# Mixture-of-experts routing from the raw residual, with the 1/rms of each token applied to logits, picks and gates

**Trace summary.** One profiled execution on the slowest core, in us unless ns is written; L12 is line 12 of the kernel. 1 busy time (PEld: TensorE's weight loads), 2 busy tenths in 40 slices (PEclk: granted clock), 3 DMA queues, 4 the chain that ended last, 5 costly groups with the idle time before them and its releaser, 6 DMA issues.

```text
span 1898.6 us, 27392 instructions
## 1 busy us (share of the span) xinstructions
PE 1812.3 (95%) x11304; PEld 1441.9 (76%) x11304; DVE 900.8 (47%) x1120; ACT 698.2 (37%) x829; POOL 166.8 (9%) x83
## 2 busy tenths in 40 slices
PE   6997879999999998999999999999999999999998
PEld 4973744554544546999987889998999898999997
DVE  4325421111111116766676576567656655566554
ACT  3424210000000005444534554455445555355443
POOL 0110000000000000111000111111111000211110
PEclk8999889999999999999989999999999999999999
DMA  9329649999999995655635155555555554345550
GB/s 338 111 89 362 242 188 421 421 422 422 422 422 422 422 421 201 196 190 181 201 124 165 63 200 182 178 198 195 182 179 209 189 175 169 134 160 196 177 193 29
DMA packets 192157, 445.63 MB, mean 235 GB/s; under 512 B 9189, under 2 KB 140638, under 8 KB 164166
## 3 DMA queue, kind: packets, MB, share of 16 engines
q1 hardware_dynamic: 188736, 437.84, 62.8%
q10 hardware_dynamic: 2918, 4.46, 0.7%
q0 software_dynamic: 416, 2.09, 0.3%
HBM read 443.29 MB, written 1.06 MB: 234 GB/s over the span
## 4 chain that ended last, share of the span: by engine, by line
PE 88%; DVE 6%; ACT 2%; issue 1%; DMA 1%; POOL 0%; ACTq 0%; DVEq 0%
PE wk L734 16%; PE wk L1124 12%; PE wk L736 8%; PE acc L706 6%; PE acc L707 6%; PE acc L708 6%; PE wk L1144 6%; PE wk L1088 3%; PE wk L706 3%; PE acc L1104 3%; PE wk L708 3%; PE wk L707 3%; PE wk L785 2%; PE wk L786 2%; DVE w_lo L536 1%
## 5 line engine op out<-in xcount | busy, mean ns | idle before, releaser
L536 DVE TENSOR_TENSOR w_lo<-ring,w_hi 128x2048 fp32r<-128x2048 f32 x197 | 450.5, 2290 | 285.8 <-ACT w_hi L527 285.6
L734 PE MATMUL wk<-h_both,w_hi 128*128 128x512 f32 x1344 | 476.4, 398 | 2.7 <-DVE gated L2262 2.4
L527 ACT ACTIVATE w_hi<-ring 128x2048 fp32r<-128x2048 f32 x198 | 377.1, 1906 | 211.8 <-PE acc L708 126.6
L736 PE MATMUL wk<-h_both,w_lo 128*128 128x256 f32 x1344 | 377.4, 281 | 0.0
L734 PEld LDWEIGHTS wk<-h_both,w_hi 128*128 128x128 f32 x1344 | 252.6, 188 | 64.3 <-DVE w_lo L536 3.2
L706 PE MATMUL acc<-hid_hi,w_hi 128*128 128x256 f32 x896 | 255.1, 285 | 4.0 <-POOL hid_lo L1893 4.0
L707 PE MATMUL acc<-hid_lo,w_hi 128*128 128x256 f32 x896 | 254.2, 284 | 0.0
L708 PE MATMUL acc<-hid_hi,w_lo 128*128 128x256 f32 x896 | 254.0, 284 | 0.0
L736 PEld LDWEIGHTS wk<-h_both,w_lo 128*128 128x128 f32 x1344 | 254.0, 189 | 0.0
L1893 POOL TENSOR_TENSOR hid_lo<-gated,hid_hi 128x512 fp32r<-128x512 f32 x44 | 124.4, 2827 | 1172.1 <-ACT hid_hi L1713 1172.1
L706 PEld LDWEIGHTS acc<-hid_hi,w_hi 128*128 128x128 f32 x896 | 172.2, 192 | 6.5 <-issue 4.5
(11 more groups left out here) (355 smaller groups left out, 2466.1 us busy)
## 6 DMA issues: line engine op xcount, KB each, us to landing
ring<-in_ffn_w_in_dram SPq DMA_DIRECT2D x88, 1024.0 KB, 5.1
ring<-in_w_gate_dram SPq DMA_DIRECT2D x64, 1024.0 KB, 13.7
ex_ring<-in_w_up_dram SPq DMA_DIRECT2D x64, 1024.0 KB, 17.0
ring<-in_ffn_w_out_dram SPq DMA_DIRECT2D x44, 1024.0 KB, 4.9
ex_ring<-in_w_down_dram SPq DMA_DIRECT2D x32, 1024.0 KB, 13.5
arena<-in_w_down_dram SPq DMA_DIRECT2D x32, 1024.0 KB, 12.6
ring<-in_w_ada_dram SPq DMA_DIRECT2D x24, 1024.0 KB, 7.0
ring<-in_b_w_in_dram SPq DMA_DIRECT2D x24, 1024.0 KB, 5.1
```

The costliest lines, as they stand in the source:

```text
L527: nc.scalar.activation(w_hi[:, v % SPLIT, 0:n], ring[:, u % RING, 0:n], ACT.Copy).then_inc(w_hi_ready, 1)
L536: eng.tensor_tensor(w_lo[:, v % SPLIT, 0:n], ring[:, u % RING, 0:n], w_hi[:, v % SPLIT, 0:n].bitcast(F32), ALU.subtract).then_inc(w_lo_rea ...
L734: mm(banks[:, m, :], wh[:, k, f], h_both[:, k, :, :], start=k == 0, stop=False, skip_group_check=True)
L736: last = mm(banks[:, m, T:2 * T], wl[:, k, f], h_hi[:, k, :], start=False, stop=k == KT - 1, skip_group_check=True)
```

**Timings so far.**

| | before |
| --- | --- |
| median of 3 runs | 1901.33 us (1900.37 to 1901.47) |
| profiled execution | 1900.38 us, span 1898.6 us |
| TensorE matmul (PE) busy | 1812.3 us, 95% |
| VectorE (DVE) busy | 900.8 us, 47% |
| ScalarE (ACT) busy | 698.2 us, 37% |
| mean DMA rate | 235 GB/s |
| chain that ended last | PE 88%, DVE 6%, ACT 2%, issue 1%, DMA 1% |

**Task.**

```python
xl = xl + gt1 * (mix_l @ w_out[l])
h2l = modulate(rms_norm(xl, g_ffn_norm[l]), sh2, sc2)          # norm * gain * (1 + sc2) + sh2
xl = xl + gt2 * hier_moe(h2l, w_router_group, b_router_group, w_router_expert, b_router_expert, w_gate, w_up, w_down)

def hier_moe(h, ...):
    g_logits = h @ w_rg + b_rg                                  # 4 groups
    grp = argmax(g_logits); p_grp = softmax(g_logits)[grp]
    e_in = (h @ w_re + b_re).reshape(t, 4, 8)[grp]              # 8 experts of that group
    top_val, top_idx = top_k(e_in, 2)
    gate = p_grp * softmax(top_val)
    # out[token] = sum over its two experts of gate * ((silu(h @ w_gate[e]) * (h @ w_up[e])) @ w_down[e])
```

**Modification.** The router multiplies the raw residual by weights that carry the gain, and the logits are then multiplied by the 1/rms of each token on the vector engine, with the shift's part added as a bias row. The rows that are transposed and gathered are the raw ones: the picks carry 1/rms, the copy out of PSUM applies gain and shift per feature, and the gates carry the mean square. Sums of squares are made as one column per token tile. Router products and squares of the first six of eight feature tiles are issued before the last residual update. Both token tiles share one chain of vector instructions. The first pair's second gather goes to another PSUM bank; the check for overflow moves behind the first picks. The fallback for overflowing experts (left out here) makes its own norm.

```diff
@@ -1048,27 +1063,42 @@
             pe.wait_ge(mix_lo_ready, 2)
             for a in range(3):
                 project3(accf[:, a * 512:(a + 1) * 512], part[a], ks=range(4), opens=False).then_inc(unit_done, 1)
+            pe.wait_ge(rt_side, 1)
+            mm(wk[:, 2, 64:100], ones, rt_sum, start=True, stop=True)
+            mm(wk[:, 2, 128:136], blk_a.rearrange("p k j -> p (k j)"), within, start=True, stop=True)
+            mm(wk[:, 2, 136:144], blk_s.rearrange("p k j -> p (k j)"), within, start=True, stop=True).then_inc(rt_side, 1)
             project3(accf[:, 1536:2048], split(U_OUT + 3)).then_inc(unit_done, 1)
-            norm(2, 0)
-
-
-            pe.wait_ge(h_shifted, 2)
-            pe.wait_ge(side_in, 16 * N_SIDE)
+            def router(ks):
+                for k in ks:
+                    for t in range(TT):
+                        last = mm(wk[:, 1, 64 * t:64 * t + 36], xT[:, k, t * P:(t + 1) * P], wra[:, k, :],
+                                  start=(k == 0 and t == 0), stop=(k == KT - 1), skip_group_check=True)
+                return last
+            pe.wait_ge(resid_ready, 3)
+            router(range(6))
+            pe.wait_ge(sq_part, 1)
+            pe.wait_ge(rt_side, 3)
             for t in range(TT):
-                o = wk[:, 1, 64 * t:64 * t + 36]
-                for k in range(KT):
-                    mm(o, hT[:, k, t * P:(t + 1) * P], wrt[:, k, :], start=(k == 0), stop=False)
-                last = mm(o, ones[0:1, :], brt[0:1, :], start=False, stop=True)
-            last.then_inc(rt_ps, 1)
+                mm(wk[:, 2, t:t + 1], sq_some[:, t * P:(t + 1) * P], ones[:, 0:1], start=(t == 0), stop=False,
+                   skip_group_check=True)
+            pe.wait_ge(sq_ready, 12)
+            for k in (6, 7):
+                for t in range(TT):
+                    last = mm(wk[:, 2, t:t + 1], scr[:, k * T + t * P:k * T + (t + 1) * P], ones[:, 0:1], start=False,
+                              stop=(k == 7), skip_group_check=True)
+            last.then_inc(ss_ready, 1)
+            pe.wait_ge(resid_ready, 4)
+            router((6, 7)).then_inc(rt_ps, 1)
             for t in range(TT):
                 for k in range(KT):
                     last = nc.tensor.transpose(accf[:, t * D + k * P:t * D + (k + 1) * P],
-                                               hT[:, k, t * P:(t + 1) * P], ident)
-            last.then_inc(h2_ps, 1)
-
-            pe.wait_ge(rt_g, 1)
-            chosen = [rt[:, 80 * t:80 * t + NE] for t in range(TT)]
+                                               xT[:, k, t * P:(t + 1) * P], ident)
+                last.then_inc(h2_ps, 1)
+            pe.wait_ge(rt_mask, 1)
+            chosen = [mask[:, t, :] for t in range(TT)]
             mm(wk[:, 3, 0:NE], before, chosen[0], start=True, stop=True)
             mm(wk[:, 3, NE:2 * NE], ones, chosen[0], start=True, stop=False)
             mm(wk[:, 3, NE:2 * NE], before, chosen[1], start=False, stop=True)
...
@@ -1078,14 +1108,17 @@
             def gather(p, i, half):
-                if half:
+                b = 1
+                if half and p == 0:
+                    b = 2
+                elif half:
                     n = 2 * p + 1
                     pe.wait_ge(xg_ready, n if i is None else i * 4 + n)
                 else:
                     pe.wait_ge(pick_ready, p + 1 if i is None else i * 2 + (p + 1))
                 for q in range(4):
                     for t in range(TT):
-                        last = mm(wk[:, 1, q * P:(q + 1) * P], h2[:, t, 4 * half + q, :], pick_at[:, t, :],
+                        last = mm(wk[:, b, q * P:(q + 1) * P], h2[:, t, 4 * half + q, :], pick_at[:, t, :],
                                   start=(t == 0), stop=(t == TT - 1))
                 last.then_inc(xg_ps, 1)
...
@@ -1113,10 +1146,12 @@
                     for j in range(2):
                         pe.wait_ge(ex_in[2 * s + j], at(16 * (p + 1), 16))
-                pe.wait_ge(xg_ready, at(2 * p + 2, 2))
+                pe.wait_ge(xg_ready, at(2 * p + 1, 2))
                 pe.wait_ge(spread_ready, at(p + 1))
                 for s in range(4):
                     both_in(s)
+                    if s == 1:
+                        pe.wait_ge(xg_ready, at(2 * p + 2, 2))
                     for q in range(4):
                         k = 4 * (s % 2) + q
                         for j in range(2):
...
@@ -1151,10 +1186,10 @@
                         gather(p + 1, i, 1)
                         turn_pick()
             pe.wait_ge(h2_ready, 2)
+            gather(0, None, 0)
+            turn_pick()
+            gather(0, None, 1)
             pe.wait_ge(rank_ready, 1)
-            gather(0, None, 0)
-            gather(0, None, 1)
-            turn_pick()
             expert_pairs(pe, expert_pair)
             pe.wait_ge(y_ready, 2 * NP)
             scatter(NP - 1)
...
@@ -1640,28 +1680,35 @@
             split_high(11)
-            norm(2, xT, 0, (resid_ready, 0, 1))
-            act.wait_ge(mod_ready, 2)
-            shift(1, hT, 0, 24)
-            act.wait_ge(rt_ps, 1)
-            A(lg, wk[:, 1, 0:128].rearrange("p (t n) -> p t n", t=2)[:, :, 0:36], ACT.Copy).then_inc(rt_sb, 1)
-            act.wait_ge(h2_ps, 1)
-            A(h2[:, 0, :, :], accf[:, 0:D].rearrange("p (q k) -> p k q", k=KT), ACT.Copy).then_inc(h2_ready, 1)
-            act.wait_ge(rt_max, 1)
-            for t in range(TT):
-
-                A(rt[:, 400 + 4 * t:404 + 4 * t], lg[:, t, 0:4], ACT.Exp, bias=rt[:, 336 + t:337 + t],
-                  accum_out=rt[:, 338 + t:339 + t])
-                A(rt[:, 80 * t + 40:80 * t + 72], rt[:, 80 * t:80 * t + 32], ACT.Exp, bias=rt[:, 340 + t:341 + t])
-                last = A(rt[:, 342 + t:343 + t], rt[:, 321 + 8 * t:322 + 8 * t], ACT.Exp, bias=rt[:, 340 + t:341 + t])
-            last.then_inc(rt_exp, 1)
+            for c in range(3):
+                square(2, xT, c, (resid_ready, 0, 1))
+            act.wait_ge(rt_side, 2)
+            A(bias_rt, wk[:, 2, 64:100], ACT.Copy)
+            A(arena[:, 7048:7064], wk[:, 2, 128:144], ACT.Copy).then_inc(rt_side, 1)
+            square(2, xT, 3, (resid_ready, 0, 1))
+            act.wait_ge(ss_ready, 3)
+            A(std_col, wk[:, 2, 0:2], ACT.Sqrt, bias=eps_col, scale=1.0 / D).then_inc(std_ready, 1)
+            A(rt[:, 316:317], eps_col, ACT.Exp)
+            def rows_of(t):
+                act.wait_ge(h2_ps, t + 1)
+                A(h2[:, t, :, :], accf[:, t * D:(t + 1) * D].rearrange("p (q k) -> p k q", k=KT),
+                  ACT.Copy).then_inc(h2_ready, 1)
+            rows_of(0)
+            act.wait_ge(rt_exp, 1)
+            A(raised, less, ACT.Exp).then_inc(rt_exp, 1)
+            rows_of(1)
             def gathered(p, i, half):
                 n = 2 * p + half + 1
                 act.wait_ge(xg_ps, n if i is None else i * 4 + n)
-                A(xg[:, p % 2, 4 * half:4 * half + 4, :].rearrange("p k s -> p (k s)"), wk[:, 1, :],
-                  ACT.Copy).then_inc(xg_ready, 1)
+                b = 2 if half and p == 0 else 1
+                for q in range(4):
+                    n = 4 * half + q
+                    last = A(xg[:, p % 2, n, :], wk[:, b, q * P:(q + 1) * P], ACT.Identity, bias=s_own[:, n:n + 1],
+                             scale=a_own[:, n:n + 1])
+                last.then_inc(xg_ready, 1)
             def expert_pair(p, i):
                 def at(v, n=1):
...
@@ -2083,7 +2140,23 @@
             V.tensor_tensor(h_lo[:, 0:4, :], mixT[:, 0:4, :], h_hi[:, 0:4, :].bitcast(F32),
                             ALU.subtract).then_inc(mix_lo_ready, 1)
             dve.wait_ge(mod_ready, 2)
+            dve.wait_ge(side_in, 16 * N_SIDE)
+            over_n = lambda v: v.rearrange("p (k o) -> p k o", o=1)
+            sh2 = mod[:, 24:32, 0:1]
+            V.tensor_tensor(wra, wrt, over_n(a_ffn).to_broadcast([P, KT, 36]), ALU.mult)
+            V.tensor_tensor(blk_a, blocks.rearrange("p (o j) -> p o j", o=1).to_broadcast([P, KT, 16]),
+                            over_n(a_ffn).to_broadcast([P, KT, 16]), ALU.mult)
+            V.tensor_tensor(blk_s, blocks.rearrange("p (o j) -> p o j", o=1).to_broadcast([P, KT, 16]),
+                            sh2.to_broadcast([P, KT, 16]), ALU.mult)
+            link(V.tensor_tensor(wsh, wrt, sh2.to_broadcast([P, KT, 36]), ALU.mult))
+            link(V.tensor_reduce(out=rt_sum, in_=wsh.rearrange("p k n -> p n k"), op=ALU.add, axis=AX_X))
+            V.tensor_tensor(rt_sum[0:1, :], rt_sum[0:1, :], brt[0:1, :], ALU.add).then_inc(rt_side, 1)
             for a in range(4):
+                if a == 3:
+                    dve.wait_ge(sq_ready, 11)
+                    link(V.tensor_tensor(sq_some, scr[:, 0:2 * T], scr[:, 2 * T:4 * T], ALU.add))
+                    link(V.tensor_tensor(sq_some, sq_some, scr[:, 4 * T:6 * T], ALU.add))
+                    V.tensor_tensor(sq_some[:, 0:T], sq_some[:, 0:T], sq_some[:, T:2 * T], ALU.add).then_inc(sq_part, 1)
```

(159 more changed lines are left out.)

**Outcome.** The edit saved 1.0% of the run time.

The changed kernel takes 1880.53 us (four runs, 1877.44 to 1882.05) against 1901.15 us (four runs, 1900.37 to 1901.47): a ratio of 0.9897, 95% interval 0.9882 to 0.9912, or 20.6 us less.

What follows compares the result with a forecast made beforehand. The prediction took DMA transfers to bound the experts. Shorter routing would gain 15.7 us at the slow clock, up to 23 at the transfer cap; taking 20.5 gave 1880.8 us, range 1876.5 to 1887.5.

Steps and rivals of the forecast that it cites:

- Norm, scale and shift leave the path, 9.7 us: Between last projection and first expert product: norm, scale and shift (217.62 to 227.34) leave the path, saving 9.7 us.
- Router products and sums: After the projection: router products stay (two tiles of 3.63 and bias), sums add about 2.6 us; last logits at 228.5.
- The vector chain hides under the transposes, 3.2 us: After the logits: the joined vector chain, some 15 instructions near 0.2, takes 3.2 us, hidden under the transposes.
- The clock mostly stays up: In the routing: TensorE gaps shrink from over 6 us to 1 to 2; if clock holds, first expert product near 234.
- Ranks, picks and both gathers: Before the first expert product, at the slow clock: 2.5 us for ranking, 1.3 for picks, 8.6 for both gathers.
- The experts are bound by transfers, and about 24 us can be won: Expert stage: DMA binds at 422 GB/s; first transfers could end near 238, so about 24 us can be won.
- The cap of 23 us: At the first expert product: with the clock staying up, the gain is capped by the transfers at 23 us.
- The sum: Whole routing: gain between 15.7 us at the slow clock and 23 at the transfer cap, taken as 20.5.
- 15.7 us (slow clock): Routing with TensorE at the slow clock throughout: first expert product near 244.6, a gain of 15.7 us.
- Rival: four evictions for one in every pair: Expert pairs: evictions push each of 15 pairs 0.8 us past its transfers; no gain kept, near 1913; chance slower 0.03.

**Why the prediction was right.**

The prediction said 1880.8 us, and 1880.5 was measured. The main cause is the one it named, the shorter way from the last projection to the first expert product: 17.7 us instead of 42.7 in the profiled execution, after which the experts take 463.2 us in both kernels, so that their end comes 24.65 us earlier. Two parts of the change make most of it, and each was shown by undoing it alone. With norm, scale and shift put back ahead of the router products and all else changed, the kernel took 1891.4 us, 10.8 us more. With the old picks put back (one token tile after the other, exponentials after the row copy, ranks behind the finished gates) and all else changed, it took 1887.9 us, beside 1899.3 us of the kernel before on that chip; the gain left is 11.5 us, so the picks are worth 9.2. By the medians these are 20.0 of the 20.6 us. By the traces the way to the first product is then 30.7 and 26.4 us, 13.0 and 8.7 more, of 25.0. Where the 3.3 us left come from is not shown: the new order of the gathers and of the overflow check was not undone alone, and two traces of the same routing differ by 2.2 us.

Step by step:

- **Norm, scale and shift leave the path, 9.7 us.** Right: put back, they took 9.7 us again (218.77 to 228.49).
- **Router products and sums.** The prediction first added up the routing at the slow clock, with the last logits at 228.5 us; its own terms (217.62, 1 of side products, 8.3 of router products with bias, 2.6 of sums) make 229.5. The logits were there at 222.97, since these products ran at a clock of 1.00 almost to their end and took 4.9 us. With nothing but a pause of 6.2 us ahead of them they took 9.6 us at 0.50, and the kernel took 1892.7 us, 12.1 us more. That the clock is part of the gain is so shown: the pause cost itself and about as much again behind it.
- **The vector chain hides under the transposes, 3.2 us.** Right: 3.5 us from the first read of the logits to the end of the mask (223.09 to 226.59), while the transposes ran to about 226.4. What the prediction did not name is what it replaced: 10.0 us from logits to ranks before, in which the row copy and the table load on the scalar engine (1.28 us) ended the wait. With the old picks back it was 9.9 us. The Trainium skill, page "ScalarE activation tables: per-element evaluation and per-set limits", section "What a function is on this engine", gives 1283 ns for the change between two sets; the trace agrees.
- **The clock mostly stays up.** Only in part. It fell to 0.50 at about 222.7 us and again for most of the first gather, which took 3.56 us where the second took 1.89. In another trace of the same routing (of a run whose edit acted only among the experts) it stayed at 0.50 from 224 to 236 us, and the way to the first product was 19.9 us. The reason given, that gaps of only 1 to 2 us are left, did not hold: at 222.7 TensorE had no gap behind it at all, and the second fall, at about 229.6 us, came within a pause of about 2 us. Ranks, picks and both gathers, put at 12.4 us at the slow clock, took 9.2, and 10.5 in the other trace.
- **The experts are bound by transfers, and about 24 us can be won.** This step was wrong. The trace of before has the transfer engines at a share of 1.01 and TensorE busy for 380.00 of 380 us, and the prediction read only the first. In the changed kernel TensorE needs 29.3 us a pair (262.76 to 292.08) and waits for no transfer there. With seven eighths of one product of each pair left out, about 45 us of TensorE in the stage, the stage shrank by 4.2 us only and TensorE waited 25.6 us for transfers: they are the next limit, close behind. The cap of 23 us did not hold either: the profiled execution moved the first product, and the end of the experts with it, by 24.6 us. Nor do the 24 and 23 come out of the prediction's own figures, in which the first transfers end near 238 us and the first expert product starts at 260.35, 22.4 us later.
- **The sum.** It was put between 15.7 us (slow clock) and 23 (cap) and taken as 20.5. The parts did not come out so: the profiled execution won 24.65 us at the end of the experts and gave 1.75 back in the dense layers, a term that the sum did not have, which leaves 22.9; the median of the runs won 20.6. Of the 1.75, 1.6 were lost to the clock in one stretch of the second block: the same products took 15.97 us at a mean granted clock of 0.68, and 14.33 at 0.76 before. The median is 3.1 us above the profiled execution, and this too goes with the clock: the second trace of the same routing is 2.2 us longer at the slow clock, and the two shorter of the four runs had a mean granted clock of 0.982, the two longer 0.979. Those longer runs were not traced, so where they lost the time is argued.
- **Rival: four evictions for one in every pair.** The strongest way to the other side was that the copies out of PSUM, now four instructions for one, push a pair past its transfers by 0.8 us. They do cost more: four of 128 columns took 1.50 us where one of 512 took 0.61. But they never reach the chain, and a pair takes 29.3 us in both kernels. The Trainium skill, page "ScalarE: Activation LUTs", section "What ACT_TABLE_LOAD costs", has a pointer for scale or bias add about 93 ns each; an estimate from its figures is 480 ns for 128 columns, and the trace has 457.

So the range was met with the right first cause and the right terms for norm and picks, and with a wrong reading of what comes after them. That reading happened to do no harm, because a stage paced by TensorE passes on a head start just as one paced by transfers does. That the point came within 0.3 us is luck: the logits came 5.5 us earlier than the slow-clock sum had them, the cap that held the sum down did not hold, and what the clock took back in the dense layers and in the longer runs was in no term.

**What to carry to other kernels.**

A serial chain ahead of a long stage can be paid twice when TensorE pauses in it: here a pause of 6.2 us, put in with nothing else changed, made the kernel 12.1 us slower, because the products behind it ran at half the clock. A row scale like 1/rms commutes with a product over the features, so products can start on raw data while the scale is made beside them; that, and taking table loads and exponentials out of the way to the one result that the next engine waits for (here the mask), was worth 9 to 11 us each. Where both a transfer share and an engine's busy time read 100%, look at the waits of each before naming the limit, or take work from one and see whether the stage gets shorter.

**What the runs showed of the hardware that was not expected.**

The granted clock fell from 1.00 to 0.50 with no pause of TensorE before it. In the changed kernel it fell at about 222.7 us; from the end of the projection on (217.9) the engine had run, back to back, products with 36 moving columns and sums with one, 44 records in 4.9 us, with weight loads as long as the products (both busy for 2.00 of 2.00 us from 220 to 222 us). The change did not bring this about: in the second block, in products with 8 moving columns, the clock fell in the same way in both kernels, at about 945.6 us before and 919.0 us now, with TensorE busy for 2.00 of 2.00 us on either side. In the kernel before, and with the inserted pause, it fell while TensorE stood without matmuls, at about 225 and 224 us. The Trainium skill, page "TensorE: Matmul & The Clock Gate", section "Part 1: The HAM clock gate (the "warmup" mystery)", says that the default state is throttled and that activity releases the throttle, with two states; the traces agree on two levels, 0.50 (1.2 GHz) and 1.00 (2.4 GHz), and show beside it a fall that no pause came before. Why it falls there is not shown.

The same code did not get the same clock in each execution: the routing of the changed kernel had 0.96 and 0.89 from 226 to 230 us in one trace and 0.50 in another, of a run that differed only among the experts. The changed kernel's runs lie 4.6 us apart (1877.44 to 1882.05), those of before in the same comparison 1.1 us.
